# Constant products in TensorE's waits around the choice of experts, two weight loads held until the first rows are gathered, and the token numbers moved between two sums

### What does this kernel compute?

```python
def hier_moe(x, w_rg, w_re, w_g, w_u, w_d):
    t = x.reshape(-1, shp[-1])
    g_logit = (t @ w_rg).astype(jnp.float32)
    g_idx = jnp.argmax(g_logit, axis=-1).astype(jnp.int32)
    ...
    e_prob = jax.nn.softmax(e_logit, axis=-1)
    top_w, top_i = lax.top_k(e_prob, TOP_K_INNER)
    ...
    return expert_dispatch(t, ids, wts, w_g, w_u, w_d).reshape(shp)

def expert_dispatch(t, ids, wts, w_gate, w_up, w_down):
    ...
    def run(args):
        tok, wb, e = args
        xb = t[tok]
        hb = jax.nn.silu(xb @ w_gate[e]) * (xb @ w_up[e])
        return (hb @ w_down[e]) * wb[:, None]
    ...

def conv_rest(u_ext, w_dw, b_dw, ln_g, ln_b, w_pw2, b_pw2):
    c = lax.conv_general_dilated(...) + b_dw
    c = layernorm(c, ln_g, ln_b)
    return jax.nn.silu(c) @ w_pw2 + b_pw2
```

### Which lines change?

A helper multiplies a constant by a constant into a PSUM bank that nothing reads afterwards, each time 128x512 in f32. It is called at seven places: six products ahead of the counts, one ahead of the token sum, three ahead of the transposes of the first unit's rows, one behind them, four ahead of the projection of layer 1, and one in the last unit of each layer. In layer 0 the load of slot 1, and in both layers the load into the spare place, also wait until the rows of the first unit have landed. On VectorE the token numbers are written ahead of the sum that gives the experts' order, where they stood behind it.

```diff
@@ SyncE, the loads ahead of the stream
                     elif s < 4:
                         sp.wait_ge(p_mm, P_MM[0, "p7_1" if s == 3 else "p4_1"])
+                        if s == 1:
+                            sp.wait_ge(m["gathered0"], 16)
...
             sp.wait_ge(r_slot, 2 * l + 1)
             sp.wait_ge(r_mm, 7 * l + 3)
+            sp.wait_ge(m["gathered0"], 16)
             odd_down_load(l, sp.value_load(sti[0:1, UL + 2:UL + 3], min_val=0, max_val=NE - 1))
@@ VectorE
                                  e_top.unsqueeze(2).broadcast_to((P, NE, NE)), ALU.is_gt))
-            link(V.tensor_reduce(order, larger, AX.X, ALU.add))
             dve.wait_ge(r_mm, 7 * l + 6)
             V.tensor_scalar(tok0, ps[:, 7, 0:1], float(FAR), None, ALU.add).then_inc(r_table, 1)
+            link(V.tensor_reduce(order, larger, AX.X, ALU.add))
@@ TensorE
+        def keep_array_clock(n, bank=4):
+
+            for _ in range(n):
+                mm(ps[:, bank, :], ident, cst[:, 0:512], start=True, stop=True)
+
...
@@ last_down_step
             ins.then_inc(m["ht"], 1)
+            keep_array_clock(1, 7)
             pe.wait_ge(m["hbt"], n + 2)
@@ layer_ffn
         def layer_ffn(l):
+            keep_array_clock(6)
             pe.wait_ge(r_ev, 4 * l + 4)
...
             ins.then_inc(r_mm, 1)
+            keep_array_clock(1)
             pe.wait_ge(r_table, 4 * l + 1)
...
+            keep_array_clock(3)
             xt_step(m, 0, 0, 16)
+            keep_array_clock(1)
             gu_step(m, 0, 0, weights(1, 1, 0), between=slot_table)
@@ layer 1
             ins.then_inc(ln_sums, 1)
+        keep_array_clock(4)
         project(1, lambda k, t: cc[:, k, t * P:t * P + rows(t)], (0, 3), [moe_base(1, s) for s in (0, 3)],
```

### Where does the old version spend its time?

How to read it: one execution, slowest core, us unless ns; L and a number is a source line. 1 busy time by engine, 2 the same in 40 slices (tenths; PEclk the granted TensorE clock), 3 DMA queues, 4 the chain that set the end, 5 groups by cost and what they waited for, 6 DMA issues and landing times.

```text
span 1923.9 us, 32863 instructions
## 1 busy us (share of the span) xinstructions
PE 1632.8 (85%) x12868; PEld 784.3 (41%) x12868; DVE 740.8 (39%) x1395; ACT 333.4 (17%) x773; POOL 213.3 (11%) x356
## 2 busy tenths in 40 slices
PE   7999899898896978888888889988978778778776
PEld 3444565555444322322232367763532222223222
DVE  5446678777547200000000269976450000000005
ACT  3100344444312000000000020014110000000001
POOL 1000223322201110110100040000021101010000
PEclk9999999999897999989989899999979999999998
DMA  9995689899736999999999989923269999999996
GB/s 354 349 363 192 235 328 350 336 365 373 287 160 228 365 427 428 420 426 427 429 427 428 419 294 326 325 70 155 87 260 415 427 426 416 427 427 428 426 427 255
DMA packets 83959, 659.22 MB, mean 343 GB/s; under 512 B 15307, under 2 KB 15436, under 8 KB 45674
## 3 DMA queue, kind: packets, MB, share of 16 engines
q1 hardware_dynamic: 59034, 569.86, 73.9%
q0 software_dynamic: 24800, 87.65, 12.0%
HBM read 643.18 MB, written 96.53 MB: 384 GB/s over the span
## 4 chain that ended last, share of the span: by engine, by line
PE 48%; DMA 33%; DVE 12%; ACT 3%; issue 3%; SPq 1%; POOL 0%; DVEq 0%; ACTq 0%; POOLq 0%
DMA ring<-in 29%; PE ps L2473 15%; PE ps L1994 6%; PE ps L2380 5%; DVE big L1897 5%; PE ps L1958 4%; PE ps L2493 3%; PE ps L2193 2%; PE ps L2669 2%; PE ps L2130 1%; PE ps L2177 1%; PE ps L2106 1%; PE ps L2260 1%; DMA out<-x 1%; PE ps L2353 1%
## 5 line engine op out<-in xcount | busy, mean ns | idle before, releaser
L2473 PE MATMUL ps<-ring,big 128*32 128x512 f32 (+1 forms) x2688 | 478.3, 651 | 130.5 <-DMA ring<-in 124.4
L1663 DVE TENSOR_TENSOR big<-big,ps 128x512 f32<-128x512 f32 x32 | 22.0, 688 | 824.5 <-PE ps L2473 778.7
L2473 PEld LDWEIGHTS ps<-ring,big 128*32 128x32 f32 (+1 forms) x2688 | 148.7, 132 | 455.7 <-issue 391.8
L807 ACT ACTIVATE big<-ps 128x512 f32<-128x512 f32 (+6 forms) x170 | 86.6, 518 | 840.1 <-PE ps L1958 527.1
L2493 PE MATMUL ps<-ring,big 128*32 128x512 f32 (+1 forms) x928 | 214.0, 602 | 19.4 <-ACT big L807 12.3
L2648 PE MATMUL ps<-act_t,ring 128*128 128x288 f32 x512 | 124.7, 406 | 2.7 <-DVE act_t L1268 2.7
L2493 PE MATMUL ps<-act_t,big 128*32 128x512 f32 (+1 forms) x416 | 99.0, 594 | 16.2 <-ACT big L807 9.5
L2648 PEld LDWEIGHTS ps<-act_t,ring 128*128 128x128 f32 x512 | 97.1, 190 | 29.7 <-issue 1.6
L1897 DVE SCALAR_TENSOR_TENSOR big<-big,par 128x512 f32<-128x512 f32 x240 | 104.0, 519 | 0.0
L1994 PE MATMUL ps<-ring,act_t 128*128 128x512 f32 x208 | 96.3, 612 | 5.3 <-DMA ring<-in 3.3
L2493 PEld LDWEIGHTS ps<-ring,big 128*32 128x32 f32 (+1 forms) x928 | 63.2, 124 | 87.0 <-issue 87.0
(11 more groups left out here) (344 smaller groups left out, 1885.3 us busy)
## 6 DMA issues: line engine op xcount, KB each, us to landing
ring<-in SPq DMA_DIRECT2D x180, 2048.0 KB, 18.8
out<-in SPq DMA_DIRECT2D x16, 4080.0 KB
ring<-in SPq DMA_DIRECT2D x128, 256.0 KB, 6.9
ring<-in POOLq DMA_DIRECT2D x128, 256.0 KB, 7.4
act_t<-in SPq DMA_DIRECT2D x16, 2048.0 KB
ring<-in SPq DMA_DIRECT2D x28, 1024.0 KB, 9.5
ring<-in SPq DMA_DIRECT2D x24, 512.0 KB, 6.2
ring<-in POOLq DMA_DIRECT2D x24, 512.0 KB, 4.8
```

Source lines behind the costliest of these rows:

```text
L807: return A_(o, i, ACT.Copy)
L2473: ins = mm(ps[half, i, :], XgT[:, par_, k, half], slot(eslots(w)[i], 8)[:, k, :], start=(k == 0), stop=(k == KC - 1))
```

### What were the times without the change?

| | before |
|---|---|
| median of 3 runs | 1922.72 us (1921.41 to 1929.5) |
| profiled execution, its own time | 1925.94 us |
| its span in the profile | 1923.9 us |
| TensorE busy | 1632.8 us (85%) |
| VectorE busy | 740.8 us (39%) |
| ScalarE busy | 333.4 us (17%) |
| GpSimd busy | 213.3 us (11%) |
| bytes moved | 659.22 MB, mean 343 GB/s |
| mean granted clock of TensorE | 0.944 |

### What was predicted before the run?

In each choice of experts waits through VectorE, TensorE, gather and first unit bound the kernel, then a full load queue. Gains 4 + 5.6 + 2.9 = 12.5 us, taken as 12, gave 1910.5 us, range 1904 to 1918.

### Faster or slower?

The kernel needs nearly the same time, 0.30% less.

| | before | after |
|---|---|---|
| median, measured side by side, 12 runs each | 1923.81 us (1920.54 to 1929.5) | 1918.33 us (1912.3 to 1924.87) |
| ratio to before | | 0.9970, 95% interval 0.9956 to 0.9984 |
| profiled execution, its own time | 1925.94 us | 1914.13 us |
| its span in the profile | 1923.9 us | 1912.0 us |
| TensorE busy | 1632.8 us (85%) | 1642.7 us (86%) |

The kernel is faster by 0.30%, 5.5 us of 1923.8, where 12 were forecast. The profiled execution of after took 4.2 us less than the median and that of before 2.1 us more, so the two traces differ by 11.9 us, about twice the medians.

What follows compares the result with a forecast made beforehand.

Steps and rivals of the forecast that it cites:

- about 4 in layer 0: Layer 0: about 9 us of idle queue filled, less 5 put back by the held 2 MB load, 4 us gained.
- 5.6 in layer 1: Layer 1: nothing of the held load's size to put back, so 5.6 us gained.
- 2.9 at the output projection of layer 1: Before the second projection: four products, 3.4 us, fit into TensorE's 4.80 us wait, and 2.9 us are gained.
- The products hold TensorE's clock through the choice of experts: Choice of experts: products in TensorE's waits should hold its granted clock, which was 0.50 in 610 to 620 us.
- an earlier start of the stream of weights is worth what it is earlier: Choice of experts: load queue is full behind it until the layer ends, so a microsecond earlier is worth a microsecond.
- the gate would start 1.9 us earlier: First gate: token numbers come about 2.5 us earlier, the rest of VectorE's chain gains only 1.2, gate starts about 1.9 earlier.
- the 0.65 us that VectorE had to spare: Choice of experts: VectorE's chain had just 0.65 us to spare before the gate's operand.
- what a shorter first gate product is worth: First unit: gate product of 10.06 us estimated at 6.9 at full clock, 16 pairs at 0.43 us.
- the next weights asked for 5 us earlier: Behind the first gate: the gate asks for the next weights about 5 us earlier.
- the held load puts back 5 us of queue: Layer 0: the held 2 MB load puts back 5 of about 9 us of filled idle queue.
- 9 us of idle queue: Layer 0: the change fills about 9 us of queue time, idle for 59% of 610 to 620 us, 44% of 620 to 630.
- seven passes at 0.87 us: Second projection: first 7 of 24 passes take 6.09 us of 13.38, 0.87 us each against 0.43 for the rest.

### Why was the prediction right in its direction and wrong in its size?

The forecast was 12 us faster: about 4 in layer 0, 5.6 in layer 1, and 2.9 at the output projection of layer 1. Measured was 5.5 us (ratio 0.9970, 0.9956 to 0.9984). The gain comes from the clock that is held up in the choice and ahead of the projection; it is smaller than forecast because asking for the first gate's next weights earlier was worth 2.4 and 3.2 us in the traced layers, and less still in the medians.

**What made it faster, and this held.** The products hold TensorE's clock through the choice of experts: over the choice the granted clock was 0.58 before (0.50 in 610 to 620 us) and 1.00 after, and the token sum takes 1.4 us instead of 2.4. With the products of the choice left out and the rest of the change kept, the kernel took 1926.63 us, 6.5 more than the whole change in the same comparison (1920.10) and no less than the kernel before (1924.73). Of this clock the Trainium skill, "TensorE: Matmul & The Clock Gate", section "Part 1: The HAM clock gate", says that the engine's lower clock is its default and that activity lifts it; the trace agrees, with 0.50 where TensorE waits and 1.00 where constants are multiplied in the same waits. Two limits stay. In the one trace without these products 3.3 us of the difference lie in the kernel's last 32 us, in an idle time of TensorE that no wait explains, so that by the traces the two layers account for 5.1 us (2.0 and 3.1). And in one of six choices that were traced with the products, that of layer 0 with both loads issued as before, the clock fell all the same, to 0.83.

**That an earlier start of the stream of weights is worth what it is earlier: shown for a later one.** With 4.9 us more on VectorE in each choice the kernel before took 10.3 us more (1935.04 against 1924.73, by the interval 6.4 to 12.3).

**That the gate would start 1.9 us earlier: nearly, it was 1.4.** The forecast named the right limit. Token numbers come 2.4 us earlier, but VectorE's chain to the gate's operand (the gathered rows as VectorE hands them on) only 0.8 where 1.2 were forecast; with the 0.65 us that VectorE had to spare that makes 1.4. TensorE now waits 2.2 us in layer 0 and 2.4 in layer 1 for it. About 0.45 us went to one short VectorE instruction that lasts until GpSimd's memset behind the gather ends: 1.35 us before, 1.80 after. The sum that was moved behind the token numbers lies on that chain too. Without the choice's products the sum's new place, with the holds, makes the operand 0.9 us later in each layer (22.2 us against 21.3 after the logits' transposes). With the products the gathered rows are turned 1.8 us before VectorE takes them, and the sum takes 1.2 us; so as an estimate from this timeline the gate would start no later with the sum in its old place. No run tried that alone.

**The step that failed: the size of the two layers, that is, what a shorter first gate product is worth.** The forecast took the gate product, 10.06 us before, to be 6.9 us in both layers after, had the next weights asked for 5 us earlier, and made of this 4 us in layer 0 and 5.6 in layer 1. Against the same trace of the kernel before, these weights were asked for 4.4 and 2.7 us earlier, and the layers took 3.0 and 4.2 us less.

In layer 1 the gate took 8.78 us in all three traces with the choice's products. The clock is 1.00 while TensorE waits the 2.4 us for its operand and falls to 0.50 inside the gate itself; a second fall costs 1.7 us in the first unit's down product (8.78 us) or in the first wide unit's gate and up (15.7). For the 5.6 us there the forecast gave no working; the stretch that it read in layer 1 has 2.5 us of idle queue. In layer 0 the gate took 7.09 us, but the falls of the clock came later: TensorE waits 1.4 us behind the shorter gate for the table that VectorE makes, then the up product takes 8.78 us as before, and the first wide unit's gate and up 15.7 us instead of 14.0. By the end of that product the lead over the same trace is 1.2 us in layer 0 and 2.7 in layer 1.

And one trace is not the kernel. The untouched kernel, traced again, had gates of 9.17 and 8.47 us in layers 0 and 1, up products of 7.09 in both, where the first trace has 8.78, and took 4.9 us less from the choice of layer 0 to the end (1320.9 against 1325.8). From the gate's operand to the first wide unit's gate and up, the three traces with the old choice (two of the kernel before, one with only the projection's products added) have 47.1 to 48.0 us in layer 0 and 44.8 to 48.0 in layer 1; after it was 48.2 and 46.7. So nothing of the gate's shorter time was gained in layer 0, and 1.3 us at most in layer 1, where one trace of the old code was even 1.9 us shorter. The two traces of the changed kernel, and one of it without the holds, agree there within 0.1 us.

The Trainium skill, "TensorE: Matmul & The Clock Gate", section "Part 1: The HAM clock gate", also says that the number of products at the lower clock varies from run to run of one kernel; the trace agrees, with 10.06 and 8.47 us for the same product in two executions of the kernel before.

**What the layers did gain.** Means of three traces with the old choice against two of the changed kernel: 1.5 and 1.3 us up to the gate's operand, -0.6 and 0.1 from there to the first wide unit's gate and up, 1.5 and 1.8 in the stream of weights behind them. That is 2.4 us in layer 0, where 4 were forecast, and 3.2 in layer 1, where 5.6 were. The stream's part fits what was moved ahead of it: in layer 0, from the transposes to its start, rate times length gives 22.8 MB after and 22.1 in the trace that was read, which is 1.7 us at the stream's 426 GB/s.

**That the held load puts back 5 us of queue: not seen.** With both loads issued as before, the kernel took 1920.51 us against 1920.10, and layer 0 was 1.2 us longer in the trace, not shorter. The forecast had these 5 us as a cost against 9 us of idle queue that would be filled. But without the holds layer 0 took 498.8 us against a mean of 500.1 with the old choice, so not 9 us but 1.2 were gained; and the held load fills time that is partly idle without it: in the 20 us behind the gate's operand the DMA share was 0.98 with the holds and 0.87 without.

**The projection: right in size.** It takes 71.2 us up to the transposes in every trace with the four products, and 74.0 to 74.1 in those without: 2.8 to 2.9 us less, with 2.9 forecast. (The forecast's own figures, seven passes at 0.87 us that would take 0.43, give 3.1.) By itself, in time, it is too small to be measured: with those four products alone the ratio was 1.0002 (0.9984 to 1.0021).

**What stays open.** By the traces the change gains 2.4 + 3.2 + 2.9 = 8.5 us, by the medians 5.5, with 3.1 to 8.5 inside the interval. The stretch ahead of the choice, which no edit touched, took from 595.3 to 606.0 us in eight traces, and three traces of the old choice are few; which of the two the other 3 us are isn't settled. The product in the last unit of each layer was never left out alone.

### What carries over to other kernels?

A saving that is a clock held up has to be read from more than one execution: here the old kernel got back 4.9 us in one of them for nothing, which is most of what the change is worth. Before a wait on TensorE is filled, follow the engine that the next product waits for: here VectorE's chain took back a microsecond of the 2.4 that the token numbers gained. A loss that only moves, as a fall of the clock did in layer 0 from the gate to the products behind it, is seen when the next few products are compared too. And before a run that leaves a part out is read as the price of that part, its trace should be compared to the end: here 3.3 of 7.9 us lay far from the products that were left out.

### What was not expected of the hardware?

The gate product of the old code took 10.03, 9.92 and 9.17 us in layer 0 in three executions, and 10.06, 9.80 and 8.47 in layer 1, with the same instructions from the logits' transposes on. One short VectorE instruction, 0.17 to 0.18 us elsewhere, took from 0.98 to 1.87 us beside GpSimd's gather and memset in the eight traces, and in those compared it ended within 0.04 us of the memset. And a stretch of 600 us that is the same in all kernels took from 595.3 to 606.0 us in eight executions, a spread of 10.7 us, about twice what the change is worth.
